# Expert results by way of memory, wider weight units, and a norm of two passes

## What was changed

Each of the first seven experts' results is written by GpSimd's queue to an internal tensor in memory, `y_rows`, 128 rows an expert. During the eighth job four indirect transfers fetch, for each token, the rows of its two experts, and VectorE multiplies them by their gates and adds them to `acc`; a row number past the stored ones gets the gate zero. The eighth expert and any further job keep the gated product. "out" rounds are left out of jobs 0 to 7, and "gates" rounds out of jobs 0 to 6. The hidden chunks are 1024, 1024, 1024 and 512 columns wide; a unit is 128 rows by 1024 columns (256 by 512 for w1 and w3 of the last chunk). w1 has PSUM banks 0 and 1, w3 banks 2 and 3, for every chunk. The norm has no pass on ScalarE: VectorE does `(x - mean) * gain` and then `* rstd + offset`.

```diff
-FE_CHUNKS = D_FE // 512
+FE_WIDTHS = [1024, 1024, 1024, 512]
+FE_CHUNKS = len(FE_WIDTHS)
+FE_TURNS = D_FE // 512
...
+def stage_units(kind, c):
+
+    return FE_WIDTHS[c] // P if kind == "w2" else D * FE_WIDTHS[c] // (P * UNIT)
+
+
 def job_units(stages):
+
     units = []
     for kind, c in stages:
+        c0, cols = sum(FE_WIDTHS[:c]), FE_WIDTHS[c]
         if kind == "w2":
-            units += [("moe_w2", 512 * c + 256 * k, 512 * h) for h in range(2) for k in range(2)]
+            units += [("moe_w2", c0 + P * k, 0, UNIT) for k in range(stage_units(kind, c))]
         else:
-            units += [("moe_" + kind, 256 * k, 512 * c) for k in range(4)]
+            rows = P * UNIT // cols
+            units += [("moe_" + kind, rows * k, c0, cols) for k in range(stage_units(kind, c))]
     return units
 
 
 def plan_rounds():
 
-
-
-
-    rounds = [("out", 0, ("w1", 0), 4), ("out", 1, ("w3", 0), 4)]
-    extra = {1: [("out", 2), ("out", 3)], 2: [("gates", 0), ("in", 0)], 3: [("in", 1)], 4: [("in", 2)], 5: [("in", 3)]}
-    for c in range(1, FE_CHUNKS):
-        rounds.append(("turn", c - 1, ("w1", c), 4))
-        places = [("w3", c), ("w2", c - 1)] if c < 3 else [("w2", c - 1)]
-        rounds += [(kind, i, place, 4) for (kind, i), place in zip(extra.get(c, []), places)]
-    rounds.append(("turn", FE_CHUNKS - 1, ("w2", FE_CHUNKS - 2), 2))
-    return rounds
+    at = [("out", 0, 4), ("out", 1, 8), ("out", 2, 12), ("out", 3, 16), ("turn", 0, 19), ("turn", 1, 22),
+          ("gates", 0, 28), ("turn", 2, 35), ("turn", 3, 38), ("in", 0, 42), ("in", 1, 46), ("in", 2, 50), ("in", 3, 54),
+          ("turn", 4, 59), ("turn", 5, 62), ("turn", 6, 76)]
+    return at
...
+    STORED = EXPERTS - 1
...
+        job_rounds.append([x for x in plan_rounds() if not (x[0] == "out" and j <= STORED or x[0] == "gates" and j < STORED)])
+        first_round.append(first_round[-1] + len(job_rounds[-1]))
...
-        he = sb("he", [P, 2, 512], F32, moe)
-        het = sb("het", [P, 2, 2, 4, P], F32R, moe)
+        he = sb("he", [P, 2, UNIT], F32, moe)
+        het = sb("het", [P, 2, 2, 8, P], F32R, moe)
...
+        yg = sb("yg", [P, 2, TT, D], F32, moe)
+        y_at = sb("y_at", [P, 2, TT], I32, moe)
+        y_at_f = sb("y_at_f", [P, 2, TT], F32, moe)
+        y_gate = sb("y_gate", [P, 2, TT], F32, moe)
...
+        y_rows = nc.dram_tensor("y_rows", [STORED * P, D], F32, kind="Internal").ap()
...
-            def normalise(i, tensor):
-
-                for t in range(TT):
-                    act.wait_ge(ln_shift, TT * i + t + 1)
-                    nc.scalar.activation(tensor[:, t, :], tensor[:, t, :], ACT.Identity,
-                                         scale=tiny[:, 4 * t + 2:4 * t + 3], bias=tiny[:, 4 * t + 3:4 * t + 4]
-                                         ).then_inc(ln_norm, 1)
...
+                            nc.scalar.activation(he[:, c % 2, 0:f], ps[:, 0:2, :].rearrange("p b c -> p (b c)")[:, 0:f],
+                                                 ACT.Silu).then_inc(w1_free, 1)
...
+                if 0 < j + h <= STORED:
+                    act.wait_ge(y_stored, 16 * (j + h))
...
-                def shift(t):
-
-                    dve.wait_ge(ln_rstd, TT * i + t + 1)
-                    stt(tiny[:, 4 * t + 3:4 * t + 4], tiny[:, 4 * t:4 * t + 1], -1.0, tiny[:, 4 * t + 2:4 * t + 3],
-                        ALU.mult, ALU.mult).then_inc(ln_shift, 1)
...
                 def rest(t):
-                    dve.wait_ge(ln_norm, TT * i + t + 1)
                     if t == 0:
                         dve.wait_ge(ln_in, 32 * (i + 1))
-                    link(tt(tensor[:, t, :], tensor[:, t, :], ln_gb[:, 0, :], ALU.mult))
-                    tt(tensor[:, t, :], tensor[:, t, :], ln_gb[:, 1, :], ALU.add).then_inc(ln_done if i < 5 else out_ready, 1)
+                    link(stt(tensor[:, t, :], tensor[:, t, :], tiny[:, 4 * t:4 * t + 1], ln_gb[:, 0, :], ALU.subtract, ALU.mult))
+                    dve.wait_ge(ln_rstd, TT * i + t + 1)
+                    stt(tensor[:, t, :], tensor[:, t, :], tiny[:, 4 * t + 2:4 * t + 3], ln_gb[:, 1, :],
+                        ALU.mult, ALU.add).then_inc(ln_done if i < 5 else out_ready, 1)
...
+            link(ts(y_at_f[:, :, :], dest[:, :, :], float(STORED * P - 1), None, ALU.min))
+            link(tt(y_gate[:, :, :], y_at_f[:, :, :], dest[:, :, :], ALU.is_equal))
+            add(tt(y_gate[:, :, :], y_gate[:, :, :], gate_w[:, :, :], ALU.mult))
+            nc.vector.tensor_copy(y_at[:, :, :], y_at_f[:, :, :]).then_inc(rows_known, 1)
+            dve.wait_ge(rows_known, 1)
+
+            GATE_AT, SELECT_AT = [17, 24], [30, 36]
+            ROWS_AT = [40, 46, 52, 58]
...
+                            tt(he[:, c % 2, 0:f], ps[:, 2:4, :].rearrange("p b c -> p (b c)")[:, 0:f], he[:, c % 2, 0:f],
+                               ALU.mult).then_inc(w3_free, 1)
...
+                        if j == STORED and n in ROWS_AT:
+                            i = ROWS_AT.index(n)
+                            dve.wait_ge(rows_in, 64)
+                            settle()
+                            add(stt(acc[:, i // 2, :], yg[:, i % 2, i // 2, :], y_gate[:, i % 2, i // 2:i // 2 + 1],
+                                    acc[:, i // 2, :], ALU.mult, ALU.add))
...
+            for j in range(STORED):
+                pool.wait_ge(y_ready, j + 2)
+                pool.dma_start(y_rows[P * j:P * j + P, :], y_sb[:, :]).then_inc(y_stored, 16)
+            pool.wait_ge(rows_known, 1)
+            pool.wait_ge(y_stored, 16 * STORED)
+            for t in range(TT):
+                for i in range(2):
+                    pool.indirect_dma_start(yg[:, i, t, :], None, y_rows[:, :],
+                                            bass.IndirectOffsetOnAxis(ap=y_at[:, i, t:t + 1], axis=0)).then_inc(rows_in, 16)
...
-                def products(n, bank, x_hi, x_lo, k0, first_, last_):
-
-                    wh, wl = take(N0 + n, 512, base)
-                    for i in range(2):
-                        mm(ps[:, bank, :], x_hi(k0 + i), wh[:, i, :], start=(first_ and i == 0), stop=False, skip_group_check=True)
-                        mm(ps[:, bank, :], x_lo(k0 + i), wh[:, i, :], start=False, stop=False, skip_group_check=True)
+                def products(n, cols, banks, x_hi, x_lo, k0, first_, last_):
+
+                    wh, wl = take(N0 + n, cols, base)
+                    k, b = UNIT // cols, cols // 512
+                    for i in range(k):
+                        for x in (x_hi, x_lo):
+                            for h_ in range(b):
+                                mm(ps[:, banks + h_, :], x(k0 + i), wh[:, i, 512 * h_:512 * h_ + 512],
+                                   start=(first_ and i == 0 and x is x_hi), stop=False, skip_group_check=True)
                     pe.wait_ge(lo_ready, base + (N0 + n + 1))
-                    for i in range(2):
-                        last = mm(ps[:, bank, :], x_hi(k0 + i), wl[:, i, :], start=False, stop=(last_ and i == 1), skip_group_check=True)
+                    for i in range(k):
+                        for h_ in range(b):
+                            last = mm(ps[:, banks + h_, :], x_hi(k0 + i), wl[:, i, 512 * h_:512 * h_ + 512], start=False,
+                                      stop=(last_ and i == k - 1), skip_group_check=True)
                     last.then_inc(unit_used, 1)
```

More of the change, by code:

```diff
@@ L194, in build_trunk, with rounds_at, round_of @@
     assert NJ % RAW == 0 and NJ % SPLIT == 0
-    stage_at = {s: 4 * i for i, s in enumerate(stages)}
-    rounds = plan_rounds()
-    NR = len(rounds)
+    stage_at, end_ = {}, 0
+    for s in stages:
+        stage_at[s] = end_
+        end_ += stage_units(*s)
+    NR = len(plan_rounds())
+    STORED = EXPERTS - 1
     FIRST = 4
     assert NR % 2 == 0
[L200 to L203, removed]
+    job_rounds, first_round = [], [FIRST]
+    for j in range(EXPERTS + OVER_MAX):
+        job_rounds.append([x for x in plan_rounds() if not (x[0] == "out" and j <= STORED or x[0] == "gates" and j < STORED)])
+        first_round.append(first_round[-1] + len(job_rounds[-1]))
+    def rounds_at(j, unit):
+        return [(first_round[j] + r, kind, i) for r, (kind, i, at) in enumerate(job_rounds[j]) if at == unit]
+    def round_of(j, kind, i):
+        return [first_round[j] + r for r, x in enumerate(job_rounds[j]) if x[0:2] == (kind, i)][0]
     ctx = ExitStack()
@@ L493, in load @@
                 rows = a[name].shape[1]
-                src = a[name].rearrange("e r c -> (e r) c")[bass.ds(expert * rows + r0, 2 * P), c0:c0 + 512]
+                src = a[name].rearrange("e r c -> (e r) c")[bass.ds(expert * rows + r0, UNIT // cols * P), c0:c0 + cols]
                 src = src.rearrange("(k p) c -> p k c", p=P)
-                sp_.dma_start(view(raw, RAW, n, 512), src).then_inc(raw_landed[n % RAW], 16)
+                sp_.dma_start(view(raw, RAW, n, cols), src).then_inc(raw_landed[n % RAW], 16)
             for i in range(LEAD):
```

(148 more changed lines are left out.)

31 lines of the change are left out of this document (14 added, 17 removed).

## The computation

```python
def layer_norm(x, g, b):
    mu = jnp.mean(xf, axis=-1, keepdims=True)
    xc = xf - mu
    var = jnp.mean(xc * xc, axis=-1, keepdims=True)
    return (xc * lax.rsqrt(var + LN_EPS)).astype(x.dtype) * g + b

def moe_ffn(x, router, w1, w3, w2):          # D_MODEL 1024, D_FF_EXPERT 3584
    ...
    logits = (xt @ router).astype(jnp.float32)
    top_val, top_idx = lax.top_k(logits, TOP_K)
    top_w = jax.nn.softmax(top_val, axis=-1)
    gates = jnp.sum(jax.nn.one_hot(top_idx, N_EXPERTS, dtype=jnp.float32)
                    * top_w[..., None], axis=1).astype(x.dtype)
    out = jnp.zeros_like(xt)
    for e in range(N_EXPERTS):
        out = out + gates[:, e:e + 1] * swiglu_ffn(xt, w1[e], w3[e], w2[e])
```

## Baseline

| what | before |
|---|---|
| median of three runs | 1869.0 us (1865.86 to 1869.07) |
| the profiled execution's own time | 1870.07 us |
| its span | 1868.2 us |
| mean granted clock of TensorE | 0.976 |
| TensorE busy | 1781.7 us, 95% |
| VectorE busy | 1501.2 us, 80% |
| ScalarE busy | 1122.5 us, 60% |
| GpSimd busy | 158.0 us, 8% |
| bytes moved | 481.29 MB, mean 258 GB/s |

### Profiler output for the unedited kernel

The page is one execution under the profiler, slowest core; times in us unless marked ns, Lnnn a source line. Parts: engine busy times, 40 slices in busy tenths (PEclk is TensorE's granted clock), DMA queues, the critical chain, the costliest instruction groups (busy, mean ns, idle before and its releaser), DMA issues.

```text
span 1868.2 us, 25336 instructions
## 1 busy us (share of the span) xinstructions
PE 1781.7 (95%) x9906; PEld 1515.1 (81%) x9906; DVE 1501.2 (80%) x1733; ACT 1122.5 (60%) x1215; POOL 158.0 (8%) x205
## 2 busy tenths in 40 slices
PE   7898989999999998779999999999999999999996
PEld 7887887999999988657878878878778788788785
DVE  7987755696568686569898898898898988988987
ACT  5331444434343444347777777777777777778775
POOL 3300000792004000000000000000000000000000
PEclk9998999999999999969999999999999999999999
DMA  8442543756644455339999999999999999999995
GB/s 303 134 154 74 181 158 92 242 170 203 187 151 120 152 183 178 91 94 335 352 345 342 341 352 343 348 337 349 351 337 351 348 340 345 345 347 349 333 348 200
DMA packets 246704, 481.29 MB, mean 258 GB/s; under 512 B 14784, under 2 KB 16848, under 8 KB 246448
## 3 DMA queue, kind: packets, MB, share of 16 engines
q1 hardware_dynamic: 243408, 468.25, 73.3%
q0 software_dynamic: 2752, 9.24, 1.5%
q10 hardware_dynamic: 416, 2.10, 0.3%
HBM read 478.48 MB, written 1.05 MB: 257 GB/s over the span
## 4 chain that ended last, share of the span: by engine, by line
PE 88%; DVE 8%; ACT 2%; issue 1%; DMA 1%; SPq 0%; POOLq 0%; POOL 0%; DVEq 0%; ACTq 0%
PE ps L1815 17%; PE ps L1814 17%; PE ps L1818 17%; PE ps L1461 6%; PE ps L1466 6%; PE ps L1462 6%; PE ps L1479 3%; PE ps L1480 3%; PE ps L1484 3%; DVE w_lo L803 2%; PE ps L1766 2%; PE ps L1772 1%; PE ps L1807 1%; PE ps L1554 1%; PE ps L1689 1%
## 5 line engine op out<-in xcount | busy, mean ns | idle before, releaser
L803 DVE TENSOR_TENSOR w_lo<-raw,w_hi 128x1024 fp32r<-128x1024 f32 x889 | 1096.5, 1256 | 263.6 <-ACT w_hi L540 145.8
L752 ACT ACTIVATE w_hi<-raw 128x1024 fp32r<-128x1024 f32 x672 | 705.0, 1061 | 178.5 <-PE ps L1818 177.1
L540 ACT ACTIVATE w_hi<-raw 128x1024 fp32r<-128x1024 f32 x217 | 228.1, 1058 | 294.9 <-PE ps L1466 202.5
L1814 PE MATMUL ps<-w_hi,xe 128*128 128x512 f32 x896 | 369.5, 412 | 0.7 <-issue 0.7
L1815 PE MATMUL ps<-w_hi,xe 128*128 128x512 f32 x896 | 355.6, 397 | 0.0
L1818 PE MATMUL ps<-w_lo,xe 128*128 128x512 f32 x896 | 282.3, 396 | 0.0
L1461 PE MATMUL ps<-xs,w_hi 128*128 128x256 f32 x1024 | 259.2, 290 | 22.0 <-DVE xs L1058 9.7
L1462 PE MATMUL ps<-xs,w_hi 128*128 128x256 f32 x1024 | 256.5, 287 | 0.0
L1461 PEld LDWEIGHTS ps<-xs,w_hi 128*128 128x128 f32 x1024 | 200.8, 196 | 26.0 <-DVE xs L1058 10.6
L1815 PEld LDWEIGHTS ps<-w_hi,xe 128*128 128x128 f32 x896 | 169.1, 189 | 42.7 <-issue 5.7
L1814 PEld LDWEIGHTS ps<-w_hi,xe 128*128 128x128 f32 x896 | 169.1, 189 | 42.3 <-issue 6.7
(11 more groups left out here) (362 smaller groups left out, 1894.2 us busy)
## 6 DMA issues: line engine op xcount, KB each, us to landing
raw<-in_moe_w SPq DMA_DIRECT2D x675, 512.0 KB, 5.3
raw<-in_ffn_w SPq DMA_DIRECT2D x66, 512.0 KB, 4.4
raw<-in_w_in SPq DMA_DIRECT2D x48, 512.0 KB, 4.1
raw<-in_xa_wv SPq DMA_DIRECT2D x16, 512.0 KB, 3.7
raw<-in_xa_wk SPq DMA_DIRECT2D x16, 512.0 KB, 3.7
raw<-in_w_out SPq DMA_DIRECT2D x16, 512.0 KB, 3.7
raw<-in_xa_wq SPq DMA_DIRECT2D x16, 512.0 KB, 4.3
raw<-in_xa_wo SPq DMA_DIRECT2D x16, 512.0 KB, 4.3
```

Of the source, the lines that this page charges most:

```text
L540: nc.scalar.activation(w_hi[:, n % SPLIT, :], raw[:, n % RAW, :], ACT.Copy).then_inc(hi_ready, 1)
L752: nc.scalar.activation(w_hi[:, m % SPLIT, :], raw[:, m % RAW, :], ACT.Copy).then_inc(hi_ready, 1)
L803: tt(w_lo[:, n % SPLIT, :], raw[:, n % RAW, :], w_hi[:, n % SPLIT, :].bitcast(F32), ALU.subtract).then_inc(lo_ready, 1)
L1814: mm(ps[:, bank, :], x_hi(k0 + i), wh[:, i, :], start=(first_ and i == 0), stop=False, skip_group_check=True)
```

## On the chip

The kernel now needs 1.6% less time.

| what | before | after |
|---|---|---|
| median | 1869.03 us (4 runs, 1865.86 to 1869.54) | 1837.01 us (4 runs, 1834.42 to 1841.53) |
| ratio to before | | 0.9835, 95% interval 0.9812 to 0.9857 |
| the profiled execution's own time | 1870.07 us | 1836.35 us |
| its span | 1868.2 us | 1834.5 us |
| TensorE busy | 1781.7 us, 95% | 1754.3 us, 96% |

What follows compares the result with a forecast made beforehand. TensorE was taken to bound the expert stage, until transfers bind. Gains of 27.5 + 1.5 + 3.7 + 3.7, less 1.5 for stalls, made 35 us, so 1834 us, range 1823 to 1852 us.

Steps and rivals of the forecast that it cites:

- The stage is paced by TensorE: Expert stage, from about 830 us on: TensorE sets the pace, so work taken off it shows in full until transfers bind.
- The sizes: Expert stage: 32 of 36 scatters removed give 27.5 us, 14 gate transposes of seven jobs an estimated 1.5 us.
- The stall at the fetch: Where the gathers of stored rows cross the weights: an estimated 1.5 us of stalls, taken off the gain.
- Wide units give TensorE nothing: Expert weight products: an expert's 84 units stay six matmuls of 512 columns each, so the new shape gains TensorE nothing.
- the way to a slower kernel: Chunk edges: undoubled banks leave TensorE waiting 1.5 us at each of 32, about 1882 us; chance of slower 0.07.
- The ceiling of transfers: Expert stage: transfers need 359 GB/s; if the 356 seen with 2 KB rows is the ceiling, about 1845 us.
- The tail: Last norm: VectorE waits from 1856.45 to 1860.22 through a ScalarE pass; the folded norm gives back about 3.7 us.
- The other norms: Norms before the last: most hide behind weight products; one more gain of the tail's size, 3.7 us, was counted.

## Looking back

### Why the prediction held, and which of its steps did not

The forecast was 1834 us in a range of 1823 to 1852, and the kernel took 1837.0. The main cause of the gain is work taken off TensorE in a stage in which TensorE never rests: 32 products of 128 x 128 x 512 numbers in plain float32, each 0.86 us long, that spread the experts' results over the tokens. With store and fetch taken out of the new kernel, so that 28 of the products came back, and with them the small transposes of seven jobs, it took 1862.0 us in place of 1837.0.

- **The stage is paced by TensorE.** Right, with casts and transfers able to follow. It was argued from TensorE's 120 busy us in 120 and from casts that waited on it for 177 us in all. It is shown by the dose: with the results of three experts stored in place of seven, jobs of 124.24 us and of 127.89 us stand in one execution, and the difference, 3.65 us, is that of four products and two transposes (4 x 0.86 + 2 x 0.11 = 3.66).
- **The sizes.** Right. 27.5 us for the 32 products and 1.5 for the transposes of gates were summed; by the distance from one copy of a result to the next the jobs show 3.68 us less each (127.91 to 124.23), 29.4 in eight, less the 0.2 us of the transposes that the last job keeps.
- **The stall at the fetch.** An estimated 1.5 us were taken off for stored rows that cross the weights on their way back. The last job is 1.97 us longer than the others, of which 0.22 are transposes, so 1.75. The chain of waits of the new kernel has a weight transfer of 9.98 us there, where the median is 5.3, and the casts waited 5.6 us for weights to land.
- **Wide units give TensorE nothing.** Right: with wide units and the old way of spreading results a job takes 127.89 us, with narrow ones 127.91. By the same numbers the way to a slower kernel, 1.5 us lost at each of 32 chunk edges, did not occur at all; with narrow units and the new banks the job is 124.24 us, as with wide ones, so no gain of the wide units hides such a loss.
- **The ceiling of transfers.** Here the reasoning was wrong, though the sum did not use it. A stretch in which the DMA engines were busy for a share of 0.99 at 356 GB/s was read as perhaps the limit for rows of 2 KB, with 1845 us as the price. The new kernel with rows of 2 KB took 1838.5 us, and moved 358 GB/s for 690 us and up to 413 GB/s around the fetch. The trace before already spoke against it, near its start, where two thirds of the bytes are weights in rows of 2 KB and the rest are inputs in longer rows (windows of the kernel before, with the columns named in the last section):

```profile
12.00:20.00 8.00, 6.85 (x56) 6.56 (x55) 5.90 (x18) 5.33 (x6) 0.00 (x0) 1.00 1.06 394
20.00:30.00 10.00, 10.00 (x86) 10.00 (x85) 9.07 (x31) 4.49 (x5) 0.00 (x0) 1.00 1.03 400
```

  So a share near 1 was no sign of a limit here. The waits of the casts say more: none for weights from 1000 to 1800 us in the kernel before, 1.6 us of 690 in the new one, 3.1 of 690 with rows of 2 KB, and 8.9 us within the 68 us from 1692 to 1760 with rows of 2 KB, when the fetch was added.
- **The tail.** This step was wrong in its wait. It took the 3.8 us from GpSimd's power (the reciprocal deviation) to VectorE's first scaling as time in which VectorE waits, and gave back 3.7 of them. The fold of the norm is worth 0.7 us there. The power that GpSimd starts at 1856.45 us in the trace before is that of the first 128 tokens; VectorE then still had the adds and statistics of the other 128 until 1859.47, and the ScalarE pass ran beside them (timeline of the kernel before):

```profile
1857.89 1.24 ACT L584 ACTIVATE acc<-acc,tiny 128x1024 f32<-128x1024 f32 x1 [7.45 <-DVE tiny L995]
...
1859.32 0.15 DVE L1008 TENSOR_SCALAR tiny<-tiny 128x1 f32<-128x1 f32 x1
...
1860.22 1.23 DVE L1035 TENSOR_TENSOR acc<-acc,ln_gb 128x1024 f32<-128x1024 f32 x1
```

  The true wait was 0.75 us (1859.47 to 1860.22), and the four passes, which now do two operations each, take 1.28 in place of 1.23 us. The tail shrank by 1.9 us between the traces before and after; 1.0 of it lies in a gap ahead of the first add, which was 3.8 us in the trace before and between 2.8 and 3.5 us in the five others.
- **The other norms.** 3.7 us were counted for one of them, by likeness to the tail, whose own 3.7 us were misread. That 2.9 us were found for four of them is luck. The kernel before with the new norm alone took 1864.7 us against 1868.6, 2.9 us of it between the first and the fifth norm: 1.1 us in TensorE's wait after the fifth norm, 1.3 us in a stretch in which the granted clock was 0.83 in place of 0.66, and 0.5 us spread over the rest. The part with the clock was in no term of the forecast, and that it comes from the norm is not shown.

Put together, 29.2 us for the expert stage less 1.75 for the stall, 2.9 for the norms of the trunk and 0.7 for the last one are 31.1 us, and the medians are 32.0 us apart (by the interval 27 to 35). The forecast of 35 us was too large by the norms: 7.4 us were counted and 3.6 measured.

### What to carry to other kernels

Where one engine is busy without a gap and the others wait for it, count its instructions and price a change by what leaves that engine; here 32 products and 14 small transposes at their measured distances gave 29.0 us for the stage, and 29.2 were measured. Price a chain at the row that ends last for all tiles: a long blank after one tile's row may be filled by the next tile's work on the same engine. An instruction that recurs exactly once a job, like the copy of a result, makes a ruler that shows a difference of 0.02 us where the totals of one kernel scatter by 3 to 7 us. And a gap in one trace is compared with the same gap in several before a change is given the credit for it.

### What the runs showed of the hardware

The DMA engines passed well over 358 GB/s on one core. Windows of the kernel after, around the fetch of the rows (stretch, length, busy time of TensorE, its weight loads, VectorE, ScalarE and GpSimd, granted clock, DMA share, GB/s):

```profile
1698.00:1705.00 7.00, 7.00 (x32) 5.64 (x31) 5.33 (x6) 5.72 (x7) 3.69 (x4) 1.00 1.02 414
1705.00:1712.00 7.00, 7.00 (x32) 5.64 (x31) 5.47 (x5) 4.16 (x5) 1.65 (x1) 1.00 1.03 420
1712.00:1720.00 8.00, 7.38 (x31) 4.73 (x30) 5.49 (x5) 5.09 (x6) 0.00 (x0) 1.00 1.03 416
```

For 22 us the core moved 414 to 420 GB/s, and here the transfers did hold the work up: TensorE stood idle for 0.6 us, and the casts waited for weights for 5.6 us between 1692 and 1760 us. The Trainium skill, in DMA: Bandwidth & Descriptors, section Specifications, gives about 358 GB/s as a core's limit at the memory and 435 GB/s as that of the fabric. The measurement is above the first and below the second; for this core alone the first did not bind.

GpSimd's power on one number a partition took 0.56 us in every norm of the kernel before. In the kernel after, half of the twelve take 1.52 us: the second of each norm, those that begin while VectorE runs the first folded pass, a three-operand instruction that reads two tensors in SBUF. They end before VectorE needs them. The Trainium skill, in GPSIMD Engine Reference, section 1. Specifications, says that GpSimd shares its SBUF interfaces with VectorE and that the two contend when a VectorE instruction has two SBUF inputs; the trace agrees, at 1.52 against 0.56 us.

The same instructions at the start of the kernel end at different times from execution to execution. Up to the first turn of tokens only the kernel before differs, in the norm ahead of it; the other five have the same code. The first turn starts at 237.6 us in the trace before, at 236.0 after, and in the four others at 237.6, 238.3, 236.2 and 235.7. Between 100 and 200 us the mean granted clock is 0.90 with TensorE busy for 85.6 us in the trace before, and 0.86 with 89.9 us after; the kernel without the store, whose trunk is that of after, has 0.90 and 85.6. The three traces with 0.90 have the later starts, those with 0.86 and 0.88 the earlier ones. So up to 2.6 us of a difference between two single traces is no effect of the code.
